# Inverse norms and mLSTM maxima spread over the partitions by DRAM rows instead of by matmuls

## The edit

The inverse norms (128 x 8) are turned on TensorE during the va pass into eight rows, copied by VectorE, stored by ScalarE's queue into a DRAM row, and loaded back with a partition broadcast into `rstd_bc` and `rstd_past`. The maxima are stored straight from `rows_z` to DRAM and loaded by four broadcasts; they are subtracted instead of added negated.

```diff
+        rstd_row = nc.dram_tensor("rstd_row", (SEQ,), F32, kind="Internal").ap()
+        M_row = nc.dram_tensor("M_row", (ML_HEADS, P), F32, kind="Internal").ap()
 # TensorE, last slot of the va pass, and behind it
                 last.then_inc(pass_mm, 1)
-            pe.wait_ge(diag_set, 3)
-            pe.wait_ge(evac, 4)
-            for i in range(2):
-                part = slice(i * TT // 2, (i + 1) * TT // 2)
-                pe.matmul(PS[:, 2 + i, :], ones_r[:], diag_hi[:, part]..., start=True, stop=False)
-                last = pe.matmul(PS[:, 2 + i, :], ones_r[:], diag_lo[:, part]..., start=False, stop=True)
-            last.then_inc(rstd_mm, 1)
+                if t == 3:
+                    pe.wait_ge(rstd_set, 1)
+                    pe.wait_ge(evac, 1)
+                    pe.transpose(PS[0:TT, 0, 0:P], stat[:, 2, 0:TT], ident[:]).then_inc(rstd_turn, 1)
             pe.wait_ge(gate_split, 2)
             for h in range(2):
                 pe.wait_ge(evac, 6 + h + 1)
...
             def kb_free(b):
-                if 2 <= b < 4:
-                    pe.wait_ge(rstd_out, 1)
+                if b == 0:
+                    pe.wait_ge(rstd_rows_set, 1)
 # TensorE, ahead of the vb pass
-            pe.transpose(PS[:, 6, ...], em[ml_rows, :], ident[ml_rows, ml_rows])
-            pe.wait_ge(gate_v, 8)
-            pe.matmul(PS[:, 7, :], ones[ml_rows, :], negM[ml_rows, :, :]..., start=True, stop=True).then_inc(gate_turn, 1)
+            pe.transpose(PS[:, 6, ...], em[ml_rows, :], ident[ml_rows, ml_rows]).then_inc(gate_turn, 1)
 # ScalarE
                 act.activation(va[:, :, t, :], PS[:, t, :]..., ACT.Copy, scale=stat[:, 2, t:t + 1]).then_inc(evac, 1)
+                if t == 4:
+                    act.wait_ge(rstd_rows_set, 1)
+                    act.dma_start(rstd_row.rearrange("(t p) -> t p", p=P), rstd_rows[:]).then_inc(rstd_stored, 16)
+                if t == 6:
+                    act.wait_ge(rstd_stored, 16)
+                    act.dma_start(rstd_bc[:], rstd_row.partition_broadcast(P)).then_inc(rstd_in, 16)
+                    act.dma_start(rstd_past[:], rstd_row[OWN * P - PAST:].partition_broadcast(P)).then_inc(rstd_in, 16)
                 if 3 <= t < 6:
                     split_hi(FIRST["kb"] + t - 3)
...
             act.activation(em[ml_rows, :], em[ml_rows, :], ACT.Exp, scale=-1.0).then_inc(gate_a, 1)
+            act.dma_start(M_row, rows_z[ml_rows, OWN * P:SEQ]).then_inc(M_stored, 16)
...
             for n in range(FIRST["vb"], FIRST["vb"] + 4):
                 split_hi(n)
+            act.wait_ge(M_stored, 16)
+            act.wait_ge(gate_turn, 1)
+            for j in range(ML_HEADS):
+                act.dma_start(M_bc[:, j, :], M_row[j].partition_broadcast(P)).then_inc(M_in, 16)
 # VectorE
-            dve.tensor_scalar(ones_r[:], ones[:], 1.0, None, ALU.mult).then_inc(diag_set, 1)
-            (high and low part of stat[:, 2]; two products of 128x1024 into diag_hi and diag_lo)
+            dve.wait_ge(rstd_turn, 1)
+            dve.tensor_copy(rstd_rows[:], PS[0:TT, 0, 0:P]).then_inc(rstd_rows_set, 1)
             lo(*unit("kb"))
-            dve.wait_ge(rstd_mm, 1)
-            dve.tensor_copy(rstd_bc[:], banks(2, 2)).then_inc(rstd_out, 1)
-            dve.wait_ge(rstd_out, 1)
-            dve.tensor_copy(rstd_past[:], rstd_bc[:, OWN * P - PAST:]).then_inc(rstd_out, 1)
+            dve.wait_ge(rstd_in, 16 * 2)
             dve.wait_ge(gate_mm, 2)
...
-            dve.scalar_tensor_tensor(negM[ml_rows, :, :], ...).then_inc(gate_v, 1)
-            dve.tensor_copy(negM_bc[:]..., PS[:, 7, :]).then_inc(gate_out, 1)
-                dve.tensor_tensor(wT[:, j, part], negM_bc[:, j, :]..., u_col[:, part, j]..., ALU.add).then_inc(w_arg, 1)
+                if h == 0:
+                    dve.wait_ge(M_in, 16 * ML_HEADS)
+                dve.tensor_tensor(wT[:, j, part], u_col[:, part, j]..., M_bc[:, j, :]..., ALU.subtract).then_inc(w_arg, 1)
 # GpSimd, ahead of the ones column of vb
             pool.wait_ge(gate_turn, 1)
+            pool.wait_ge(M_stored, 16)
```

More of the change, by code:

```diff
@@ L212, in hybrid_block @@
             em = sb("em", [GATE_ROWS, P], where=used)
-        negM_bc = sb("negM_bc", [P, ML_HEADS, P])
+        M_bc = sb("M_bc", [P, ML_HEADS, P])
         rstd_past = sb("rstd_past", [P, PAST + P])
@@ L220, in hybrid_block @@
         gate_bias = sb("gate_bias", [GATE_ROWS, 1])
-        with ExitStack() as used:
-            og = sb("og", [P, ML_WIDTH], where=used)
-        negM = sb("negM", [GATE_ROWS, ML_HEADS, P])
+        og = sb("og", [P, ML_WIDTH])
         em_col = sb("em_col", [P, ML_HEADS])
@@ L272, in hybrid_block @@
             rstd_bc = sb("rstd_bc", [P, SEQ], where=norm)
-            diag_hi = sb("diag_hi", [P, TT, P], F32R, where=norm)
-            diag_lo = sb("diag_lo", [P, TT, P], F32R, where=norm)
-            ones_r = sb("ones_r", [P, P], F32R, where=norm)
+            rstd_rows = sb("rstd_rows", [TT, P], where=norm)
         with ExitStack() as gates:
@@ L369, in hybrid_block @@
         sumsq, rooted, rstd_set = sem("sumsq"), sem("rooted"), sem("rstd_set")
-        rstd_split, diag_set, rstd_mm, rstd_out = sem("rstd_split"), sem("diag_set"), sem("rstd_mm"), sem("rstd_out")
+        rstd_turn, rstd_rows_set, rstd_stored, rstd_in = (sem("rstd_turn"), sem("rstd_rows_set"), sem("rstd_stored"),
+                                                          sem("rstd_in"))
+        M_stored, M_in = sem("M_stored"), sem("M_in")
         act_hi, act_lo, own_set = sem("act_hi"), sem("act_lo"), sem("own_set")
@@ L584, in _ @@
             pe.wait_ge(gate_a, 5)
-            pe.transpose(PS[:, 6, 4 * GATE_ROWS:4 * GATE_ROWS + ML_HEADS], em[ml_rows, :], ident[ml_rows, ml_rows])
-            pe.wait_ge(gate_v, 8)
-            pe.matmul(PS[:, 7, :], ones[ml_rows, :], negM[ml_rows, :, :].rearrange("p h t -> p (h t)"),
-                      start=True, stop=True).then_inc(gate_turn, 1)
+            pe.transpose(PS[:, 6, 4 * GATE_ROWS:4 * GATE_ROWS + ML_HEADS], em[ml_rows, :],
+                         ident[ml_rows, ml_rows]).then_inc(gate_turn, 1)
             def vb_free(b):
@@ L594, in vb_free @@
                     pe.wait_ge(qb_step, 1)
-                else:
+                elif b < 7:
                     pe.wait_ge(aug_set, 3)
-                    pe.wait_ge(gate_out, (1, 3, 4)[b - 5])
+                    pe.wait_ge(gate_out, (1, 3)[b - 5])
             unit_pass("vb", by_token, vb_free)
@@ L1282, in _ @@
                               ALU.add).then_inc(gate_v, 1)
[L1284 to L1287, removed]
             dve.scalar_tensor_tensor(g_q_col[0:FOX_DIM, :], g_q_col[0:FOX_DIM, :], FOX_DIM ** -0.5, g_k_col[:],
@@ L1369, in _ @@
             dve.tensor_copy(em_col[:], PS[:, 6, 4 * GATE_ROWS:4 * GATE_ROWS + ML_HEADS]).then_inc(gate_out, 1)
-            dve.tensor_copy(negM_bc[:].rearrange("p h t -> p (h t)"), PS[:, 7, :]).then_inc(gate_out, 1)
             for i in range(TAPS):
@@ L1436, in weight_args @@
                 part = slice(half * TT // 2, (half + 1) * TT // 2)
-                dve.tensor_tensor(wT[:, j, part], negM_bc[:, j, :].unsqueeze(1).to_broadcast([P, TT // 2, P]),
-                                  u_col[:, part, j].unsqueeze(2).to_broadcast([P, TT // 2, P]), ALU.add).then_inc(w_arg, 1)
+                if h == 0:
+                    dve.wait_ge(M_in, 16 * ML_HEADS)
+                dve.tensor_tensor(wT[:, j, part], u_col[:, part, j].unsqueeze(2).to_broadcast([P, TT // 2, P]),
+                                  M_bc[:, j, :].unsqueeze(1).to_broadcast([P, TT // 2, P]),
+                                  ALU.subtract).then_inc(w_arg, 1)
                 if half:
```

## The program it belongs to

```python
def hybrid_mixer(x, ...):
    h = rms_norm(x, g_mix)                       # x * rsqrt(mean(x*x) + EPS) * g
    (qa, ka, va, fa, qb, kb, vb, ib, fb, ob, ga, gb) = jnp.split(h @ w_in, split_points, axis=-1)
    ...
    ya = fox_attention(qa, ka, va, logf_a)
    qb, kb = jnp.split(causal_conv_silu(concat(qb, kb)), 2)
    hb = mlstm_chunkwise(qb, kb, vb, logi_b, logf_b)   # weights exp(D - m_t), m_t a running maximum per head
    yb = head_layer_norm(hb, g) * sigmoid(ob)
    return (sigmoid(ga) * (ya @ w_fox_out) + sigmoid(gb) * (yb @ w_mlstm_out)) @ w_o
x = x + hybrid_mixer(x, ...); x = x + swiglu_ffn(x, ...)     # 1024 tokens, width 1024, d_ff 2816, float32
```

## Baseline

| | |
|---|---|
| time, median of 3 | 418.96 us (418.85 to 419.08) |
| span of the profiled execution, slowest core | 417.8 us (cores: 413.0 to 417.8 us) |
| TensorE busy | 405.7 us, 97% |
| VectorE / ScalarE / GpSimd busy | 285.9 / 222.4 / 49.5 us |
| mean DMA rate | 185 GB/s |

### One profiled run, no edit

One profiled execution on the slowest core, in us unless ns is written; L12 is line 12 of the kernel. 1 busy time (PEld: TensorE's weight loads), 2 busy tenths in 40 slices (PEclk: granted clock), 3 DMA queues, 4 the chain that ended last, 5 costly groups with the idle time before them and its releaser, 6 DMA issues.

```text
span 417.8 us, 5127 instructions; the slowest of 8 cores (413.0 to 417.8 us)
## 1 busy us (share of the span) xinstructions
PE 405.7 (97%) x2019; PEld 333.6 (80%) x2019; DVE 285.9 (68%) x333; ACT 222.4 (53%) x265; POOL 49.5 (12%) x48
## 2 busy tenths in 40 slices
PE   8699999999999999999999999999998999999996
PEld 7488878888888888888878878998565888888885
DVE  3470453724899215977189999748785999998891
ACT  3567633511123342322596976418555997886760
POOL 1060251020203201574000000000000000000000
PEclk9899999999999999999999999999999999999999
DMA  7999550021111116221066564496689999999931
GB/s 180 319 314 311 182 202 8 2 100 50 52 50 50 52 50 229 74 103 50 0 201 234 178 242 151 131 327 213 241 287 313 312 332 344 338 309 337 337 159 52
DMA packets 22288, 77.45 MB, mean 185 GB/s; under 512 B 2772, under 2 KB 3300, under 8 KB 22264
## 3 DMA queue, kind: packets, MB, share of 16 engines
q1 hardware_dynamic: 21816, 76.77, 55.2%
q0 software_dynamic: 304, 0.35, 0.3%
q10 hardware_dynamic: 144, 0.00, 0.0%
HBM read 76.52 MB, written 0.52 MB: 184 GB/s over the span
## 4 chain that ended last, share of the span: by engine, by line
PE 69%; DVE 18%; DMA 7%; ACT 3%; issue 2%; SPq 1%; DVEq 0%; ACTq 0%
DVE W_lo L422 13%; PE PS L441 7%; PE PS L443 7%; PE PS L442 7%; DMA W_raw<-w_slots 5%; PE PS L456 3%; PE PS L454 3%; PE PS L455 3%; PE PS L505 3%; PE PS L507 3%; PE PS L506 3%; PE PS L725 3%; DMA xT<-x_by_dim 2%; PE PS L649 2%; PE PS L479 2%; PE PS L481 2%
## 5 line engine op out<-in xcount | busy, mean ns | idle before, releaser
L422 DVE TENSOR_TENSOR W_lo<-W_raw,W_hi 128x1024 fp32r<-128x1024 f32 x104 | 123.7, 1228 | 50.7 <-ACT W_hi L925 50.6
L925 ACT ACTIVATE W_hi<-W_raw 128x1024 fp32r<-128x1024 f32 x113 | 116.4, 1056 | 73.0 <-PE PS L456 19.6
L441 PE MATMUL PS<-W_hi,actT_hi 128*128 128x512 f32 x128 | 50.0, 390 | 0.0
L443 PE MATMUL PS<-W_hi,actT_lo 128*128 128x512 f32 x128 | 49.9, 390 | 0.0
L442 PE MATMUL PS<-W_lo,actT_hi 128*128 128x512 f32 x128 | 49.8, 389 | 0.0
L851 PE MATMUL PS<-W_hi,h_hi 128*128 128x512 f32 (+1 forms) x96 | 36.5, 380 | 1.8 <-DVE h_lo L1576 1.8
L853 PE MATMUL PS<-W_hi,h_lo 128*128 128x512 f32 (+1 forms) x96 | 35.9, 373 | 0.0
L852 PE MATMUL PS<-W_lo,h_hi 128*128 128x512 f32 (+1 forms) x96 | 35.7, 372 | 0.0
L422 POOL TENSOR_TENSOR W_lo<-W_raw,W_hi 128x1024 fp32r<-128x1024 f32 x9 | 23.3, 2589 | 67.6 <-ACT W_hi L925 67.6
L505 PE MATMUL PS<-W_hi,actT_hi 128*128 128x512 f32 x62 | 24.9, 401 | 3.8 <-DVE actT_lo L1195 3.8
L441 PEld LDWEIGHTS PS<-W_hi,actT_hi 128*128 128x128 f32 x128 | 24.0, 188 | 5.7 <-DVE W_lo L422 0.8
(11 more groups left out here) (255 smaller groups left out, 753.2 us busy)
## 6 DMA issues: line engine op xcount, KB each, us to landing
W_raw<-w_slots SPq DMA_DIRECT2D x125, 512.0 KB, 8.7
X<-x SPq DMA_DIRECT2D x8, 512.0 KB, 12.2
xT<-x_by_dim SPq DMA_DIRECT2D x7, 512.0 KB, 9.1
W_raw<-w_slots SPq DMA_DIRECT2D x2, 256.0 KB, 4.8
g_ffn_bc<-g_ffn SPq DMA_DIRECT2D x1, 512.0 KB, 4.5
x_own<-x SPq DMA_DIRECT2D x1, 512.0 KB, 8.3
G_raw<-w_gates SPq DMA_DIRECT2D x1, 448.0 KB, 7.9
real_rows<-real SPq DMA_DIRECT2D x1, 272.0 KB
```

The source lines that it names most:

```text
L422: return engine.tensor_tensor(lo, raw(n), hi.bitcast(F32), ALU.subtract)
L441: pe.matmul(PS[:, t, :], actT_hi[:, k, tok], hi[:, cols], start=k == 0, stop=False)
L443: last = pe.matmul(PS[:, t, :], actT_lo[:, k, tok], hi[:, cols], start=False, stop=k == KT - 1)
L925: act.activation(parts(n)[0], raw(n), ACT.Copy).then_inc(hi_set, 1)
```

## Expected

TensorE, busy for 97% of the span, was taken to bound the kernel where the change acts. Two savings add: 418.96 - 0.4 - 0.45 = 418.1 us, between 417.2 and 419.3.

## Measured

Run time stayed within half a per cent, down by 0.4%.

| | before | after |
|---|---|---|
| median, 13 runs each | 419.06 us | 417.36 us |
| ratio of after to before | | 0.996 (0.9944 to 0.9977), so 1.0 to 2.3 us less |
| profiled execution: time, span of the slowest core | 418.96 us (median of the three first runs), 417.8 us | 417.08 us, 415.3 us |
| spans of the cores | 413.0 to 417.8 us | 412.9 to 415.3 us |

In one of the 13 runs before and two of the 13 after, some cores ran at a lower granted TensorE clock and the time was over 2% longer; such runs are in every median here, and ratios leave them out.

What follows compares the result with a forecast made beforehand.

Steps and rivals of the forecast that it cites:

- The norms, forecast at 0.4 us: End of the va pass: spread's 0.92 us goes, but the store's issue delays bank 6's copy; gates start 0.4 us earlier.
- The maxima, forecast at 0.45 us: Ahead of the vb pass: spread's 1.10 us goes, but the first slot's low part, ready at 163.82, limits the saving to 0.45 us.
- The broadcasts land long before use: Loads of the spread norms and maxima from DRAM: claimed to arrive long before they are used; no size given.
- The strongest way to slower: Norms' store takes 8.7 us, bank 7's copy comes near 61.8, TensorE waits some 3 us at the gates' second half: 421 us.
- ScalarE's late issues had slack: Late in ScalarE's stream: the four added issues were claimed to fall where it has slack; no size given.

Runs made afterwards that it cites:

- the first four experiments: Changed kernel with only norms through DRAM: 1.0005; kernel before with only maxima so: 0.9979; changed kernel with TensorE's removed work put back: 0.9977; with VectorE's: 0.9941.

## Looking back

### Why the prediction was right in direction and half the measured size

The forecast was 418.1 us, 0.86 us less than before, in a range of 417.2 to 419.3; 417.36 us was measured, 1.7 us less (1.0 to 2.3). The change took four matmuls (0.9 us) out behind the va pass and one float32 matmul ahead of the vb pass. What the forecast said of the mechanism holds and is the main cause of the outcome: the kernel is bound by TensorE at both places, and the time is what TensorE no longer does there. The gate matmuls start 0.9 us earlier after the va pass (1.15 us down to 0.27, on all eight cores), the vb pass starts 0.97 us earlier after the gate rows' transposes (1.71 us down to 0.74 to 0.76, on six of the eight), and the new transpose takes 0.12 us back: 1.7 us in sum. From the last va matmul to the end of the vb pass's stage it was 153.6 us before and 151.9 after.

With matmuls of the same shapes put back on other data, all else as in the changed kernel, both lengths returned (1.13 and 1.71 us) and this stretch was 153.6 us again on every core. With VectorE's removed work put back instead, it was 152.0 us, and the time stayed at 0.9941 (0.9911 to 0.997) of before.

Both terms of the forecast were too small by half, in the same direction. The measured time lies 0.2 us inside the range's lower end, so that the range held it is in part luck.

- **The norms, forecast at 0.4 us, worth 0.9 less 0.12 us.** The step that failed: "it now issues the store ahead of that copy; its own issue takes 0.40 us", so the copy that frees bank 6 would end 0.4 us later and hold the gates. The path was right: after the change the gates start 0.14 to 0.15 us behind the end of that copy on every core, with no slack left. The duration was near (0.49 to 0.53 us). What was wrong is that ScalarE pays for it in full. ScalarE's sequencer issued it at 48.12 on core 0, the activation before it started at 48.15 and ran 0.68 us, and the next one followed after 0.60 us, where the kernel before has 0.57. In these traces the issue runs beside the activation handed over before it, and only what outlasts that activation is a delay. With four stores in a row, 1.5 us of issues, ScalarE stood 0.92 us idle and the gates started 1.3 to 1.5 us after the last va matmul instead of 0.3. An issue isn't always so short: that of the norms' second load, 524 bytes to each partition, took 0.44 us on four cores and 1.15 to 1.46 us on the other four, where it held bank 7's copy by 0.2 to 0.5 us; the second half of the gates, which needs that copy, started at least 2.4 us behind its end, so nothing waited. The Trainium skill (Advanced Engine Details and Errata, Engine Queue Depths) gives ScalarE an instruction queue of depth 8; the trace agrees in kind, though it doesn't show the depth, with the issue of the norms' load at 51.25, ahead of the start (51.61) of the copy that precedes it in the program.
- **The maxima, forecast at 0.45 us, worth 0.97 us on most cores.** The step that failed: the low part of the first vb slot, ready 1.18 us after the first transpose, "doesn't move" and bounds the pass. That was read from one core, where the slot's load came late. On the eight cores before, its low part was ready from 0.4 to 1.2 us after the first transpose, on four of them later than 1.0 us, and the pass can't start ahead of 0.74 us anyway. How many cores are late varies from execution to execution. After the change six cores start there and two wait, 0.4 and 0.5 us. On those two the forecast's figure is right (0.43 and 0.54 us saved). The slowest core of the profiled execution was one of them.
- **"The broadcasts land long before use": wrong for the norms, without cost.** The load of 512 KB from one row of 4 KB landed 7.1 us after its issue, the small one behind it 9.9 us, among the weight loads. VectorE's first use started at 61.59, 1.5 us behind the end of the gate matmuls (60.08); before, it started at 63.18, right at their end.

```profile
59.68 0.40 PE L538 MATMUL PS<-actT_lo,G_parts 128*112 128x512 f32 x1
...
61.59 1.23 DVE L1237 TENSOR_TENSOR rows_u<-PS,rstd_bc 16x1024 f32<-16x1024 f32 x1 [7.82 <-DMA rstd_past<-rstd_row]
```

  TensorE didn't wait: the gate rows' banks are wanted only later in the kb pass, and from the gates' end to stage B it took 99.9 us in both kernels. No run tested how much slower the loads could be before it does.
- **The strongest way to slower** was a store that takes the 8.7 us of a weight load. The store was issued at 48.53 and the load that waits for it at 51.25, so it took 2.7 us at most. The Trainium skill (DMA: Bandwidth & Descriptors, Anatomy of one DMA) puts the fixed part of a transfer issued from GpSimd near 2 us, most of it the receipt from the target memory; this store, issued from ScalarE, is of that size.
- **ScalarE's late issues had slack**, as forecast. Four loads of the maxima in a row show 1.78 us of issues from 165.05 and 0.80 us of idle ScalarE ahead of the table load:

```profile
164.99 1.07 ACT L916 ACTIVATE W_hi<-W_raw 128x1024 fp32r<-128x1024 f32 x1 [1.14 <-DMA W_raw<-w_slots]
165.05 1.78 ACTq L1018 DMA_DIRECT2D M_bc<-M_row  x4
...
166.86 1.28 ACT L1020 ACT_TABLE_LOAD   x1 [0.80 <-issue]
```

What stays open: the time alone never separated the parts. The norms alone measured 1.0005 (0.9977 to 1.0033) of before and the maxima alone 0.9979 (0.9956 to 1.0003). The last va matmul of the slowest core starts anywhere from 52.2 to 55.1 us in the profiled executions of the kernels before and after and the first four experiments, which is more than the whole effect, and later stages vary too. With TensorE's work put back the time was 0.9977 (0.9947 to 1.0007), which holds both no gain and the whole one. The attribution to two parts rests on stage lengths, which hardly vary from core to core.

### What to carry to other kernels

Where one engine is busy without gaps, price a change by the start-to-start distance of the instructions around it, not by busy time, and read that distance on every core, since one core's late DMA can pass for a bound. A DMA issue on ScalarE's queue cost nothing here while the activation handed over before it still ran, and beyond that its excess: one of 0.5 us behind an activation of 0.7 us was free, a row of four was not. Which copy or wait bounds a stage can be read rightly and still be priced wrongly, so test the price on its own. When an effect is smaller than the spread of the slowest core's start, put the removed work back as dummies and compare stage lengths.

### What the runs showed of the hardware that was not expected

- Four float32 matmuls of four rows by 512 columns in a row halved TensorE's granted clock, from 1.00 to 0.50, on all eight cores; on core 0 it fell at 166.7 us and rose again at 173.7. One such matmul (1.10 us) left it at 1.00. The engine was never idle in that time. On core 1 the four took 3.6 us at full clock (162.60 to 166.21) and the fall came behind them, on core 0 it came during them and they took 5.2 us.
- A float32 transpose of 8 columns between fp32r matmuls cost 0.12 us of TensorE's time, though its own row shows 0.27 us.
- VectorE's copy of 131 columns took 2.62 us before, while GpSimd was at work on a weight slot. In the kernel with VectorE's work put back it took 0.23 us on core 3, where it started (57.87) just ahead of GpSimd's operation (57.91), and 3.20 us on core 0, where it started (54.10) during one (53.56 to 56.33).
